# Where the pieces of a dense product stand in a two-directional scan: between the directions, in place of behind the second

**Trace summary.** The page is one execution under the profiler, slowest core; times in us unless marked ns, Lnnn a source line. Parts: engine busy times, 40 slices in busy tenths (PEclk is TensorE's granted clock), DMA queues, the critical chain, the costliest instruction groups (busy, mean ns, idle before and its releaser), DMA issues.

```text
span 3727.4 us, 74653 instructions
## 1 busy us (share of the span) xinstructions
PE 3663.0 (98%) x30526; PEld 3361.0 (90%) x30526; DVE 2618.3 (70%) x3744; ACT 1863.8 (50%) x2379; POOL 0.2 (0%) x4
## 2 busy tenths in 40 slices
PE   9999999999999999999999999999999999999999
PEld 7999988999898889899988888888888988899899
DVE  7799977887745875667776666565675877766564
ACT  5444445445555544467455544444543555454653
POOL 0000000000000000000000000000000000000000
PEclk9999999999999999999999999999999999999999
DMA  6555544435555556544555555555556521135454
GB/s 223 179 179 185 185 147 160 159 125 175 200 180 203 181 181 209 209 151 171 191 179 183 191 182 190 187 186 191 186 179 217 167 79 60 60 125 173 137 194 167
DMA packets 92633, 636.01 MB, mean 171 GB/s; under 512 B 10272, under 2 KB 13728, under 8 KB 18656
## 3 DMA queue, kind: packets, MB, share of 16 engines
q1 hardware_dynamic: 92352, 632.04, 49.6%
HBM read 623.58 MB, written 8.42 MB: 170 GB/s over the span
## 4 chain that ended last, share of the span: by engine, by line
PE 63%; DVE 2%; ACT 1%; issue 1%; DMA 0%; SPq 0%; DVEq 0%; ACTq 0%
PE ps_gemm L356 24%; PE ps_gemm L358 12%; PE ps_gemm L345 10%; PE ps_gemm L342 6%; PE ps_gemm L2209 1%; PE ps_aux L2209 1%; PE ps_gemm L2275 1%; PE ps_aux L2275 1%; PE ps_gemm L2198 1%; PE ps_aux L2381 1%; ACT w_hi L272 1%; DVE ring_r L278 0%; PE ps_aux L1381 0%; DMA ring<-in_rwkv_v 0%; PE ps_aux L2198 0%
## 5 line engine op out<-in xcount | busy, mean ns | idle before, releaser
L278 DVE TENSOR_TENSOR ring_r<-ring,w_hi 128x1024 fp32r<-128x1024 f32 x1156 | 1398.3, 1214 | 887.8 <-ACT w_hi L272 880.2
L272 ACT ACTIVATE w_hi<-ring 128x1024 fp32r<-128x1024 f32 x1155 | 1208.3, 1050 | 1297.5 <-PE ps_gemm L356 663.1
L356 PE MATMUL ps_gemm<-arena_r,w_hi 128*128 128x512 f32 x5568 | 1403.5, 394 | 13.1 <-ACT w_hi L1225 8.2
L356 PEld LDWEIGHTS ps_gemm<-arena_r,w_hi 128*128 128x128 f32 x5568 | 1003.6, 189 | 198.1 <-issue 12.2
L358 PEld LDWEIGHTS ps_gemm<-arena_r,ring_r 128*128 128x128 f32 x5568 | 759.6, 191 | 68.0 <-DVE ring_r L278 14.1
L358 PE MATMUL ps_gemm<-arena_r,ring_r 128*128 128x256 f32 x5568 | 778.0, 283 | 9.9 <-DVE ring_r L278 9.6
L345 PE MATMUL ps_gemm<-arena_r,w_hi 128*128 128x256 f32 (+2 forms) x4896 | 645.1, 284 | 8.7 <-DVE arena L711 2.8
L345 PEld LDWEIGHTS ps_gemm<-arena_r,w_hi 128*128 128x128 f32 (+2 forms) x4896 | 609.4, 190 | 13.3 <-issue 4.0
L345 PE MATMUL ps_gemm<-arena_r,ring_r 128*128 128x256 f32 (+3 forms) x2448 | 348.0, 284 | 7.2 <-DVE ring_r L278 7.1
L345 PEld LDWEIGHTS ps_gemm<-arena_r,ring_r 128*128 128x128 f32 (+3 forms) x2448 | 314.7, 190 | 12.4 <-DVE ring_r L278 10.8
L342 PE MATMUL ps_gemm<-w_hi,arena_r 128*128 128x256 f32 x1856 | 243.8, 284 | 0.0
(11 more groups left out here) (390 smaller groups left out, 2619.2 us busy)
## 6 DMA issues: line engine op xcount, KB each, us to landing
ring<-in_ff SPq DMA_DIRECT2D x128, 1024.0 KB, 4.9
ring<-in_w_out SPq DMA_DIRECT2D x48, 1024.0 KB, 4.9
ring<-in_gate SPq DMA_DIRECT2D x32, 1024.0 KB, 5.0
ring<-in_conv_b SPq DMA_DIRECT2D x16, 1024.0 KB, 5.0
ring<-in_gla_v SPq DMA_DIRECT2D x16, 1024.0 KB, 5.0
ring<-in_conv_z SPq DMA_DIRECT2D x16, 1024.0 KB, 5.0
ring<-in_conv_out SPq DMA_DIRECT2D x16, 1024.0 KB, 5.0
ring<-in_gla_z SPq DMA_DIRECT2D x16, 1024.0 KB, 5.0
```

The lines of the kernel that those rows point to most:

```text
L272: nc.scalar.activation(w_hi[q % 2][:, 0:size], ring[slot][:, part], ACT.Copy).then_inc(hi_ready, 1)
L278: nc.vector.tensor_tensor(ring_lo[slot][:, part], ring[slot][:, part], w_hi[q % 2][:, 0:size].bitcast(F32), ALU.subtract).then_inc(lo_read ...
L356: mm = nc.tensor.matmul(halves, w, r_both[:, :, kk, :], start=q == 0 and k == 0, stop=False)
```

**Old kernel.**

| What | Value |
| --- | --- |
| time, median of 3 runs | 3734.46 us (3729.78 to 3736.68) |
| profiled execution, its time | 3729.15 us |
| its span | 3727.4 us |
| TensorE (PE) busy over the span | 98% |
| VectorE (DVE) busy over the span | 70% |
| ScalarE (ACT) busy over the span | 50% |
| one stretch of the scan, 3075 to 3120 us (45.00 us): PE busy | 43.11 us |
| the same stretch: DVE busy | 34.47 us |
| the same stretch: ACT busy | 22.25 us |
| mean granted TensorE clock in the stretch | 1.00 |

**Reference program.**

```python
def step(st, inp):                      # d: direction, h: head
    r_t, w_t, k_t, v_t, a_t, b_t = inp
    sa = jnp.einsum('dbhij,dbhj->dbhi', st, a_t)
    st = st * w_t[..., None, :] + sa[..., None] * b_t[..., None, :] + v_t[..., None] * k_t[..., None, :]
    y = jnp.einsum('dbhij,dbhj->dbhi', st, r_t)
    return st, y
_, ys = lax.scan(step, s0, xs)
y = ys[:, 0] + ys[::-1, 1]
```

```python
proj = h @ w_in     # of it: z_mla (1024 columns) and mla_qkv_a (1024 columns)
```

**Change tried.** The table of positions is replaced. A key is a step and a direction; the value lists the pieces (quarter, piece) that are issued behind that step's matmuls of that direction. With direction 0 a piece stands between the two directions of the step. The order of the pieces and their number, 12 in an iteration, stay as they are.

```diff
-            PIECES = {("tok", 1): ((0, 0),), ("gram", 1): ((0, 1),), ("d2", 0): ((0, 2),), ("d4", 1): ((1, 0),), ("d8", 1): ((1, 1),), ("b8", 1): ((1, 2),),
-                      ("n1", 1): ((2, 0), (2, 1)), ("n2", 1): ((2, 2), (3, 0)), ("w", 1): ((3, 1),), (("s", 2), 1): ((3, 2),)}
+            PIECES = {("tok", 0): ((0, 0),), ("tok", 1): ((0, 1),), ("gram", 0): ((0, 2),), ("d2", 0): ((1, 0),), ("d4", 0): ((1, 1),), ("d8", 0): ((1, 2),), ("b8", 0): ((2, 0),),
+                      ("n1", 0): ((2, 1),), ("n2", 0): ((2, 2),), ("cz", 0): ((3, 0),), ("w", 0): ((3, 1),), (("s", 2), 1): ((3, 2),)}
```

**After the run.** The kernel needs nearly the same time, 0.47% more.

The changed kernel takes 3749.95 us (median of 6 runs, 3746.45 to 3755.35) where the kernel before took 3735.26 us beside it: a ratio of 1.0047, 95% interval 1.0036 to 1.0057. It is slower by 14.7 us, and the interval lies clear of 1. The forecast was 3738 us (3728 to 3749) with no clear change.

What follows compares the result with a forecast made beforehand. The prediction took TensorE as nearly always occupied in the scan. Near zero at cz, 0.3 us at w and up to 0.7 us possibly returning gave a middle of 0.5 us per step, 4 us in eight: 3738 us, range 3728 to 3749.

Steps and rivals of the forecast that it cites:

- That the change is neutral wherever neighbouring steps have one piece each: Scan steps with one piece each: each direction's result keeps the other direction's matmuls and one piece as cover, so no cost.
- The wait ahead of cz: Between n1 and cz: TensorE arrives 3.44 us after n1, the identity sum ends at 4.38 us, a new wait of 0.94 us.
- What was set against it: At n2 and behind cz: the 0.71 us gap and the 0.40 us wait go, together 1.11 us, leaving near zero.
- The open eviction behind w: Ahead of the state hops: w's 0.60 us eviction lies open, partly hidden by direction 0's hop; estimate 0.3 us.
- The strongest way to a slower kernel: In n2 and behind w: gap and eviction both stay open, 1.0 to 1.4 us per step, about 3744 us.

**Why the prediction was wrong.**

The forecast was no clear change, 3738 us with 3728 to 3749 as its range: a new wait ahead of cz, nearly paid for by two waits that go, and a small new one behind w. The kernel took 3749.95 us against 3735.26 us before.

The main cause: with a piece between the two directions of a step, a result of the second direction leaves TensorE one piece later relative to the first direction's next work, and at three spots the first direction, or the hop, needs something that ScalarE or VectorE can only do behind that result. TensorE then stands still for 0.51 us ahead of b8, 1.38 us ahead of cz and 0.46 us ahead of the hops. Nearly all of it hangs on three of the ten places between the directions: with the pieces of d4, n1 and w put back behind the second direction and the rest left between, the kernel took 3734.66 us, ratio 0.9999 to the kernel before; and with the same counts of pieces but all of them behind the second direction it took 3729.03 us, against 3749.95 us for the change.

- **That the change is neutral wherever neighbouring steps have one piece each: wrong, and this is the step that failed.** The prediction followed each direction by itself: its result has the other direction's matmuls and one piece as cover, in either order. For a single direction that is true. But VectorE serves both in one order. The first direction's sum with the identity behind d8 stands in its program behind the second direction's sum of d4 and two masks; it began at 3097.11 us, because the second direction's copy of d4 had begun only at 3094.91 us. Between the second direction's d4 and the first's b8 two pieces lay before and one lies after. So the distance that counts is from the second direction to the first one's step after next. The wait is 0.51 us in eight iterations, 4.1 us, where the sum had none. With the pieces of d4 and w put back it vanished, and so did the wait behind w: 3736.55 us.
- **The wait ahead of cz: place and cause right, size too small.** Forecast were 0.94 us, measured 1.38 us in seven of eight iterations, 9.6 us. VectorE's part was right: the sum with the identity ended 4.35 us after ScalarE's copy of n1 began (3103.25 to 3107.60 us), as before (3089.75 to 3094.10 us); the forecast's 4.38 us count from the end of n1, 0.03 us earlier. TensorE came earlier than reckoned: it stood idle from 3106.36 us, 3.11 us after that copy began, where the forecast had 3.44 us after n1. The forecast set the end of n1 at the start of the piece behind it, but without a piece the next matmuls overlap the tail of n1: in the changed kernel the first ones of n2 (line 2275) start before the records of n1 (line 2268) end, as this timeline of it shows.

```profile
3102.06 1.09 PE L2268 MATMUL ps_aux<-arena 64*64 64x64 f32 x30
3102.94 0.27 PE L2275 MATMUL ps_gemm<-arena 64*64 64x64 f32 x2
```

  A further 0.14 us pass from the end of VectorE's sum at 3107.60 us to the matmul at 3107.74 us. The Trainium skill says in "Perfetto Trace Analysis", section "Summary: the profiler window per engine type", that TensorE's end in a profile is estimated and that the propagation of a semaphore is not in the profile of either engine. The 0.14 us agree with it; the overlap is compatible with an estimated end but does not show one. With the piece of n1 alone put back behind the second direction this wait was gone, and the kernel took 3743.27 us.
- **What was set against it: right in direction, too large, and for the gap by luck.** The forecast set 1.11 us per step against the wait: a gap of 0.71 us inside n2, which was to fall into the new wait, and a wait of 0.40 us behind cz, which the new piece was to cover. Both vanished, but they had been smaller. The gap had stood at about that size in five of eight iterations only, 3.75 us in the whole scan with two short ones. The 0.40 us is the length of ScalarE's copy in the chain; TensorE idled 0.27 us there, 2.16 us in the scan, as this row of the kernel before shows.

```profile
3097.82 0.46 PE L2338 MATMUL ps_gemm<-arena 64*64 64x64 f32 x16 [0.27 <-ACT arena L2388]
```

  Against the 9.6 us at cz they give back 5.9 us, so this pair costs 3.7 us where the forecast had nearly zero. And the gap did not fall into the wait: n2 of the changed kernel runs without it, and it was gone as well with all pieces behind the second direction, where the wait at cz was 0.2 us. Why it went was not shown.
- **The open eviction behind w: right in kind, too small.** The forecast was 0.3 us. TensorE idles 0.46 us there, 3.7 us in all, and from w to the end of an iteration 0.50 us are lost (sums of medians of the distances between first matmuls, 9.56 us before and 10.06 us after).
- **The strongest way to a slower kernel: nearer in time than the forecast, but not for its reason.** It let the gap in n2 and the eviction behind w both stay open, 1.0 to 1.4 us per iteration, and named 3744 us. The eviction stayed open, the gap did not; the scan lost 16.4 / 8 = 2.05 us. What it lacked is mostly b8 and the wait at cz. Idle time in the view of waits rose by 12.2 us; the other 4.2 us of the scan do not show as idle time between records, and two places that hold some of it were seen. From d2 of the first direction to d2 of the second 0.30 us more pass in each iteration. And the view understates the wait at b8: from the first matmul of the second direction's d8 to the first of b8 1.20 us pass in the changed kernel, and 0.51 us with the pieces of d4 and w put back, where nothing waits. So 0.69 us are lost, of which 0.51 us stand outside the records. First the row of the changed kernel, then the two of that run:

```profile
3096.39 0.69 PE L2275 MATMUL ps_aux<-arena 64*64 64x64 f32 x32
```

```profile
3093.11 0.69 PE L2275 MATMUL ps_aux<-arena 64*64 64x64 f32 x32
3093.62 0.65 PE L2275 MATMUL ps_gemm<-arena 64*64 64x64 f32 x32
```

- **The counts of pieces per step are not the cause.** With them alone changed the kernel was as fast as before or a little faster (ratio 0.9989, 0.9979 to 0.9998). Nor does a cost of each interruption explain the loss: with the pieces of d4, n1 and w put back seven pieces stayed between the directions, and the kernel took 3734.66 us, as long as the kernel before. A small cost of an interruption is not excluded, since the scan was then still 6 us longer than with all pieces behind, and 3 us of these show as no wait.

The Trainium skill says in "Trainium Architecture — The Big Picture", section "Inside one NeuronCore", that every engine runs a stream of instructions of its own and that engines meet only at semaphores. The wait at b8 agrees with this: the matmul's semaphore came from an instruction whose own input was ready, but which stood in VectorE's stream behind one that was late.

**What to carry to other kernels.**

When filler work is moved between two chains that take turns, do not count the cover of each chain alone: write down the program of every engine that both share, and for each result find the instructions that stand behind it there, the other chain's too. Filler that is moved ahead also brings its own inputs: one piece issued a step earlier, ahead of its rounded weights, made this kernel 12 us slower (3762.13 against 3749.95 us). Where a chain has one long round trip, as the 4.4 us from n1 to cz here, the filler belongs behind the result that starts it.

**What the runs showed of the hardware.**

The gap of about 0.7 us inside n2 of the kernel before, for which the profile names no releaser, sits between matmuls of one group. It stood at 0.66 to 0.71 us in five of eight iterations of the same work and at 0.17 us or less in the others. With all pieces behind the second direction, where the largest wait near it is 0.2 us ahead of cz, it was gone. So it depends on where the instructions stand and not on the work alone; what causes it was not tested.

A wait that the profile gives as idle time can cost more than it shows. At b8 the view of waits has 0.51 us; the distance between the first matmuls of the two steps grew by 0.69 us, because the records of the step before last 0.69 us where its 32 matmuls are followed after 0.51 us when nothing waits.
